# A first-stage LayerNorm issued in three steps over three feed-forward chunks instead of in one

## The chip, the cores and the metric

The kernel runs on the 8 cores of one Trainium2 chip. Each core computes one of the 8 sequences of the batch, with the same program and its own data. The metric is the device time in microseconds (us) of the slowest core.

Engines are named as the profile names them: PE is TensorE (its weight loads are shown apart, as PEld), DVE is VectorE, ACT is ScalarE, POOL is GpSimd, SP is the engine that issues most loads.

## The reference

One encoder layer on x of shape (8, 4096, 1024), float32:

```python
m = hybrid_mixer(x, ...)                 # 12 heads of dilated window attention || a conv module; @ w_out
x = layer_norm(ALPHA * x + m, ln1_g, ln1_b)          # ALPHA = 2 ** 0.25
h = x @ w_ffn_in                                     # (1024, 2 * 2816)
gate, up = split(h)
gate = depthwise_conv(gate, width 3)                 # over positions
f = (silu(gate) * up) @ w_ffn_out                    # (2816, 1024)
x = layer_norm(ALPHA * x + f, ln2_g, ln2_b)
```

`layer_norm` takes mean and variance over the 1024 features of a position and applies a gain and a bias.

## The kernel before, in words

The kernel works in stages divided by barriers. The first ones project the input and compute the mixer into a DRAM tensor `mixTd`. The last one, from about 1359 us to the end, is the one that the change touches. It holds everything behind the mixer: the product with `w_out`, the first LayerNorm, the gated feed-forward and the second LayerNorm.

**Two interleaved streams.** The 4096 positions are 32 tiles of 128. The first stream makes a tile j of the LayerNorm's output and its transpose, in four functions:

- `s1_A1` (L844): loads of the mixer's tile and of x on SP's queue, then 16 matmuls with `w_out` into two PSUM banks (L858).
- `s1_A2` (L863): `layer_norm` (L810). DVE adds the scaled x to the two banks (L813, L816); ACT reads the sum twice for the sum and the sum of squares (L819, L820); DVE makes mean and variance in three operations on 128x1 (L822, L823, L824); ACT takes the square root (L826), for which another activation table is loaded than for Silu; DVE takes the reciprocal (L827) and makes three passes over 128x1024 (L828, L830, L831). Behind it stand the store of the result to DRAM on POOL's queue (L871) and ACT's conversion to bf16 (L874).
- `s1_B1` (L877): 8 PE transposes of the bf16 tile (L885).
- `s1_B2` (L890): one DVE copy of the transposes into `x1T` (L895).

The second stream is `stage2(g)` (L905), for g = 0 to 7, over a group of four tiles (512 positions). It has 22 chunks of 128 hidden features, and then the product with `w_ffn_out` (L998, 176 matmuls) with the second LayerNorm of each of its tiles (`ln2`). A chunk issues, on three engines:

- PE: 8 gate matmuls (L926), 8 matmuls of two columns for the neighbouring positions (L931), 8 up matmuls (L936).
- ACT: copies the gate bank (L943, e0), scales the same bank (L947, e2), and after DVE's two operations takes Silu (L957, e5).
- DVE: copies the two border columns (L944, e1), adds the two neighbour taps (L950 and L953, e3 and e4), and multiplies with the up bank into `aT` (L959, e6).

Gate and up share a ring of three PSUM banks (3, 4, 5). So the up matmuls of a chunk wait for e2 of the chunk before, and the gate matmuls of a chunk wait for e6 of two chunks before. The two-column result has one bank (7), and its matmuls wait for e1 of the chunk before.

**What sets the order.** `P.op` appends an instruction to the list of its engine; each engine works through its list strictly in that order, and waits on semaphores where an operand comes from another engine. The program order is therefore written by hand. After the instructions of chunk c, `stage2` calls the hook of c, if there is one: for the four tiles j = 4g+5 to 4g+8 (i = 0 to 3) the hooks are A1 at chunk 5i, A2 at 5i+1, B1 at 5i+3 and B2 at 5i+4. The tiles 0 to 4 are made one after the other ahead of `stage2(0)` (L1006), and the last group has no hooks, so 27 tiles are hooked: four in each of groups 0 to 5, three in group 6.

Whatever a hook appends for an engine stands behind chunk c's last instruction and ahead of chunk c+1's first one on that engine.

Of the kernel before, what the change touches and what calls it, by code (L numbers as in the profile page):

```python
# [183 lines left out]
def build(debug=False, stop_after="C"):  # L184
# [22 lines left out]
    with contextlib.ExitStack() as st:  # L207
# [567 lines left out]
        with contextlib.ExitStack() as stD:  # L775
# [33 lines left out]

            def layer_norm(banks, resid, resid_dep, gcol, bcol, out_t, out_free, extra_deps):  # L810
                yi, y, yfree = y_r.get()
                si, stt, sfree = st_r.get()
                a0a = P.op("dve", lambda e: e.scalar_tensor_tensor(  # L813
                    out=y[:, 0:512], in0=resid[:, 0:512], scalar=ALPHA, in1=bank(banks[0]),
                    op0=ALU.mult, op1=ALU.add), [resid_dep, yfree, extra_deps])
                a0 = P.op("dve", lambda e: e.scalar_tensor_tensor(  # L816
                    out=y[:, 512:1024], in0=resid[:, 512:1024], scalar=ALPHA, in1=bank(banks[1]),
                    op0=ALU.mult, op1=ALU.add), [resid_dep, yfree, extra_deps, a0a])
                a1 = P.op("act", lambda e: e.activation(out=junk[:], in_=y[:], func=AF.Copy, accum_out=stt[:, 0:1]), [a0, sfree, junk_last[0]])  # L819
                a2 = P.op("act", lambda e: e.activation(out=junk[:], in_=y[:], func=AF.Square, accum_out=stt[:, 1:2]), [a0, a1])  # L820
                junk_last[0] = a2
                b0 = P.op("dve", lambda e: e.tensor_scalar_mul(out=stt[:, 2:3], in0=stt[:, 0:1], scalar1=1.0 / D), [a1])  # L822
                b1 = P.op("dve", lambda e: e.tensor_tensor(out=stt[:, 3:4], in0=stt[:, 2:3], in1=stt[:, 2:3], op=ALU.mult), [b0])  # L823
                b2 = P.op("dve", lambda e: e.scalar_tensor_tensor(out=stt[:, 4:5], in0=stt[:, 1:2], scalar=1.0 / D, in1=stt[:, 3:4],  # L824
                                                                  op0=ALU.mult, op1=ALU.subtract), [b1, a2])
                b3 = P.op("act", lambda e: e.activation(out=stt[:, 5:6], in_=stt[:, 4:5], func=AF.Sqrt, bias=epsT[:], scale=1.0), [b2, c_eps])  # L826
                b4 = P.op("dve", lambda e: e.reciprocal(out=stt[:, 6:7], in_=stt[:, 5:6]), [b3])  # L827
                n0 = P.op("dve", lambda e: e.tensor_scalar(out=y[:], in0=y[:], scalar1=stt[:, 2:3], scalar2=stt[:, 6:7],  # L828
                                                           op0=ALU.subtract, op1=ALU.mult), [b4, a2])
                n1 = P.op("dve", lambda e: e.tensor_tensor(out=y[:], in0=y[:], in1=bcv[:, gcol * D:(gcol + 1) * D], op=ALU.mult), [n0, ld_bc])  # L830
                n2 = P.op("dve", lambda e: e.tensor_tensor(out=out_t[:], in0=y[:], in1=bcv[:, bcol * D:(bcol + 1) * D], op=ALU.add), [n1, out_free])  # L831
                y_r.release(yi, [n2])
                st_r.release(si, [n0])
                return (a0a, a0), n2
# [29 lines left out]
            def s1_A2(j):  # L864
                ri_, xr, ldx, bi_, b, mm = s1a.pop(j)
                fi, x1f, ffree = x1f_r.get()
                a0, n2 = layer_norm(b, xr, ldx, 0, 1, x1f, ffree, [mm])
# [205 lines left out]
```

How the kernel before makes its waits and increments, by code:

```python
            def body(e):  # L122
                waited = {}
                for o in ops:
                    need = {}
                    for d in o.deps:
                        if d.eng == "pe" and o.eng == "pe" and not d.is_dma:
                            continue
                        sem, val = d.sigval
                        k = id(sem)
                        if k not in need or need[k][1] < val:
                            need[k] = (sem, val)
                    for k, (sem, val) in need.items():
                        if waited.get(k, 0) >= val:
                            continue
                        waited[k] = val
                        e.wait_ge(sem, val)
                    inst = o.fn(e)
                    if o.needed:
                        sem, val = o.sigval
                        inst.then_inc(sem, o.ninc)
                if engname == "sp":
                    need = {}
                    for d in final_waits:
                        sem, val = d.sigval
                        k = id(sem)
                        if k not in need or need[k][1] < val:
                            need[k] = (sem, val)
                    for k, (sem, val) in need.items():
                        if waited.get(k, 0) >= val:
                            continue
                        waited[k] = val
                        e.wait_ge(sem, val)
```

## Time and profile before

| | |
|---|---|
| median of 3 runs | 2937.51 us (2934.75 to 3029.48) |
| the profiled execution | 2934.02 us, its slowest core's span 2932.3 us |
| spans of the 8 cores in it | 2918.9 to 2932.3 us, granted TensorE clock 0.791 to 0.796 |
| PE busy | 2282.9 us (78%) |
| DVE busy | 1345.2 us (46%) |
| ACT busy | 1260.4 us (43%) |
| chain that ended last, by engine | PE 57%, ACT 14%, DVE 13%, issue 10%, DMA 3% |

The profile is that of the slowest core of one execution. Busy shares are averages over the stages. The chain that ended last is followed back from the last instruction, at each step to what released it or to the instruction before it on its engine. The granted clock is a share of TensorE's full rate of 2.4 GHz; 0.50 is 1.2 GHz. A row of the timeline gives the start, the length, the engine and the line; where several instructions were merged, x8 is their count, and the length of merged matmuls includes the tail of the last one. A number in brackets at its end is the engine's idle time before it.

### The profile page before, as it was taken

How to read it: one execution, taken by the hardware profiler on the slowest of the kernel's cores; microseconds unless marked ns; L12 is line 12 of the kernel's file. 1: busy time of each engine (PE TensorE's matmuls, PEld its weight loads, DVE VectorE, ACT ScalarE, POOL GpSimd, SP SyncE). 2: the span in 40 equal slices, each digit the busy share in tenths (PEclk: the TensorE clock that was granted, in tenths of full speed). 3: DMA queues.
4: the chain of work that ended last, by engine and by line, in shares of the span. 5: the costliest groups of instructions: out<-in, count | busy, mean ns of one | idle time of the engine just before them, and what ended most of it. 6: DMA issues, size and time to landing. Idle time of an engine off the chain costs nothing.

```text
span 2932.3 us, 37295 instructions; the slowest of 8 cores (2918.9 to 2932.3 us)
## 1 busy us (share of the span) xinstructions
PE 2282.9 (78%) x11968; PEld 1063.3 (36%) x11968; DVE 1345.2 (46%) x2445; ACT 1260.4 (43%) x1851; POOL 470.4 (16%) x471
## 2 busy tenths in 40 slices
PE   2999999858879888783476878678688786687997
PEld 1545444333424434331233333333333333333443
DVE  2444432416445454452354544554545545444464
ACT  1333333444665656652243343443433434434342
POOL 7000000045545545342000000000000000000000
PEclk9999999955555555555688988889889898888998
DMA  7233320095555534006232332333323323333331
GB/s 172 94 123 108 108 81 12 15 207 94 124 98 105 122 55 131 17 1 127 98 119 84 130 115 104 114 113 108 108 78 134 119 99 114 104 115 104 109 132 70
DMA packets 231309, 298.22 MB, mean 102 GB/s; under 512 B 88528, under 2 KB 176720, under 8 KB 228688
## 3 DMA queue, kind: packets, MB, share of 16 engines
q1 hardware_dynamic: 170672, 237.11, 25.7%
q0 software_dynamic: 60448, 58.73, 9.9%
q8 instruction: 102, 1.67, 0.2%
q14 instruction: 87, 0.71, 0.1%
HBM read 253.85 MB, written 78.64 MB: 113 GB/s over the span
## 4 chain that ended last, share of the span: by engine, by line
PE 57%; ACT 14%; DVE 13%; issue 10%; DMA 3%; POOL 1%; DVEq 1%; ACTq 0%; another core or an unknown queue 0%; SPq 0%; POOLq 0%
PE ps L998 11%; PE ps L641 10%; PE ps L370 9%; PE ps L683 8%; PE ps L926 4%; PE ps L496 4%; PE ps L858 4%; PE ps L936 3%; DVE d_tt L950 3%; DVE d_tt L953 3%; ACT d_tt L947 2%; ACT c_dsh L722 2%; ACT d_ss L957 2%; DVE d_y L830 2%; DMA u_win_b<-w_in 2%
## 5 line engine op out<-in xcount | busy, mean ns | idle before, releaser
L936 PE MATMUL ps<-d_x1T,d_wb 128*128 128x512 bf16 x1408 | 379.5, 418 | 50.8 <-ACT d_tt L947 50.8
L655 ACT ACTIVATE c_pt<-ps 128x384 bf16<-128x384 f32 (+2 forms) x384 | 283.0, 741 | 255.0 <-PE ps L641 254.6
L641 PE MATMUL ps<-c_qt,c_kt 64*128 64x192 bf16 (+2 forms) x1416 | 367.8, 397 | 25.2 <-DMA c_kt<-KTd 25.2
L683 PE MATMUL ps<-c_pt,c_v 128*128 128x192 bf16 (+2 forms) x1416 | 287.8, 352 | 123.3 <-POOL c_pt L664 42.1
L926 PE MATMUL ps<-d_x1T,d_wb 128*128 128x512 bf16 x1408 | 338.6, 384 | 32.6 <-DVE d_gext L944 32.5
L998 PE MATMUL ps<-d_wfo_b,d_aT 128*128 128x512 bf16 x1408 | 321.6, 393 | 30.7 <-DVE d_aT L959 30.7
L370 PE MATMUL ps<-u_win_b,a_xT 128*128 128x512 bf16 (+1 forms) x1280 | 269.8, 372 | 8.7 <-DMA u_win_b<-w_in 8.7
L664 POOL TENSOR_TENSOR c_pt<-c_pt,s_mstd 128x960 bf16<-128x960 bf16 (+1 forms) x109 | 222.4, 2048 | 197.3 <-ACT c_pt L655 197.2
L683 PEld LDWEIGHTS ps<-c_pt,c_v 128*128 128x128 bf16 x1416 | 135.5, 127 | 314.9 <-issue 293.0
L704 DVE TENSOR_TENSOR c_acc<-ps,c_acc 128x256 f32<-128x256 f32 (+1 forms) x288 | 217.8, 757 | 59.4 <-PE ps L683 53.4
L819 ACT ACTIVATE d_junk<-d_y 128x1024 bf16<-128x1024 f32 x64 | 67.6, 1057 | 392.4 <-DVE d_y L816 359.9
L957 ACT ACTIVATE d_ss<-d_tt 128x512 f32<-128x512 f32 x176 | 110.8, 630 | 273.5 <-DVE d_tt L953 273.1
L931 PE MATMUL ps<-d_xh,d_wb 128*128 128x2 bf16 x1408 | 60.6, 164 | 206.0 <-DVE d_gext L944 205.6
L998 PEld LDWEIGHTS ps<-d_wfo_b,d_aT 128*128 128x128 bf16 x1408 | 141.2, 101 | 211.1 <-issue 56.2
L959 DVE TENSOR_TENSOR d_aT<-ps,d_ss 128x512 bf16<-128x512 f32 x176 | 121.8, 692 | 203.6 <-ACT d_ss L957 188.1
L926 PEld LDWEIGHTS ps<-d_x1T,d_wb 128*128 128x128 bf16 x1408 | 134.0, 98 | 206.0 <-issue 60.2
L936 PEld LDWEIGHTS ps<-d_x1T,d_wb 128*128 128x128 bf16 x1408 | 133.7, 104 | 205.6 <-issue 101.6
L641 PEld LDWEIGHTS ps<-c_qt,c_kt 64*128 64x128 bf16 x1416 | 142.7, 134 | 162.1 <-issue 130.5
L950 DVE SCALAR_TENSOR_TENSOR d_tt<-d_gext,s_pp,d_tt 128x512 f32<-128x512 f32 x176 | 132.3, 752 | 131.4 <-ACT d_tt L947 127.4
L370 PEld LDWEIGHTS ps<-u_win_b,a_xT 128*128 128x128 bf16 x1280 | 127.8, 101 | 143.6 <-issue 29.2
L664 DVE TENSOR_TENSOR c_pt<-c_pt,s_mstd 128x960 bf16<-128x960 bf16 (+1 forms) x83 | 68.7, 828 | 212.9 <-ACT c_pt L655 212.8
L931 PEld LDWEIGHTS ps<-d_xh,d_wb 128*128 128x128 bf16 x1408 | 59.6, 98 | 256.3 <-issue 223.5
(120 smaller groups left out, 2555.4 us busy)
## 6 DMA issues: line engine op xcount, KB each, us to landing
d_wb<-wfis SPq DMA_DIRECT2D x176, 512.0 KB, 3.3
a_xf<-x SPq DMA_DIRECT2D x32, 512.0 KB, 5.9
d_xr<-x SPq DMA_DIRECT2D x32, 512.0 KB, 5.3
x1d<-d_x1f POOLq DMA_DIRECT2D x32, 512.0 KB, 2.9
d_x1r<-x1d SPq DMA_DIRECT2D x32, 512.0 KB, 4.9
out<-d_ot POOLq DMA_DIRECT2D x32, 512.0 KB, 2.9
Vd<-a_vt SPq DMA_DIRECT2D x32, 384.0 KB, 2.4
c_v<-Vd SPq DMA_DIRECT2D x6, 2048.0 KB, 20.4
```

What stands on the lines that cost most here:

```text
L370: mm = P.op("pe", lambda e, b=b, dc=dc, k=k, cg=cg, ncol=ncol, xT=xT: e.matmul(bank(b, ncol), lhsT=xT[:, dc, k * 128:(k + 1) * 128], rhs=w ...
L641: mm = P.op("pe", lambda e, sb_=sb_, col=col, n=n, kv=kv, qv=qv: e.matmul(ps[:, sb_ * 512 + col: sb_ * 512 + col + n], lhsT=kv, rhs=qv, st ...
L655: ex = P.op("act", lambda e, pt=pt, sb_=sb_, ncol=ncol, c0=c0: e.activation(out=pt[:, c0:c0 + ncol], in_=ps[:, sb_ * 512 + c0: sb_ * 512 + ...
L664: mo = P.op(("pool" if ((ci % 7) % 2) == 0 else "dve"), lambda e, pt=pt, mk=mk, ncol=ncol, c0=c0: e.tensor_tensor(out=pt[:, c0:c0 + ncol], ...
L683: pvm = P.op("pe", lambda e, ob=ob, vv=vv, pt=pt, col=col, n=n, o0=qlo - ch["M0"], k=k: e.matmul(ps[:, ob * 512 + o0: ob * 512 + o0 + n], ...
L704: ev = P.op("dve", lambda e, av=av, ob=ob, nq=nq: e.tensor_tensor(out=av, in0=ps[:, ob * 512: ob * 512 + nq], in1=av, op=ALU.add), [pvm, a ...
L926: mg = P.op("pe", lambda e, dc=dc, wb=wb, hb=hb: e.matmul(bank(hb), lhsT=wb[:, dc, 0:128], rhs=x1T[:, dc, :], start=(dc == 0), stop=(dc == ...
L936: mu = P.op("pe", lambda e, dc=dc, wb=wb, ub_=ub_: e.matmul(bank(ub_), lhsT=wb[:, dc, 128:256], rhs=x1T[:, dc, :], start=(dc == 0), stop=( ...
L950: e3 = P.op("dve", lambda e, tt_=tt_, gext=gext, c=c: e.scalar_tensor_tensor(out=tt_[:], in0=gext[:, 0:512], scalar=pp[:, 72 + c * 3: 72 + ...
L957: e5 = P.op("act", lambda e, ss=ss, tt_=tt_: e.activation(out=ss[:], in_=tt_[:], func=AF.Silu), [e4, sfree])
L959: e6 = P.op("dve", lambda e, ss=ss, ub_=ub_, c=c: e.tensor_tensor(out=aT[:, c, :], in0=bank(ub_), in1=ss[:], op=ALU.mult), [e5, mu, aT_fre ...
L998: mm = P.op("pe", lambda e, half=half, c=c, k=k, b_=b_: e.matmul(bank(b_), lhsT=aT[:, c, k * 128:(k + 1) * 128], rhs=wfo_b[:, c, half * 51 ...
```

## The change

`layer_norm` is cut into three closures: step 1 (the two additions and the two ACT passes), step 2 (three small DVE operations and the square root), step 3 (reciprocal, three DVE passes). `layer_norm` itself calls them one after the other, so the second LayerNorm and the five tiles ahead of the first group keep their order. For the hooked tiles, `s1_A2` becomes `s1_A2a` (step 1), `s1_A2b` (step 2) and `s1_A2c` (step 3, the store and the bf16 conversion), at the chunks 5i+1, 5i+2 and 5i+3. B1 moves from 5i+3 to 5i+4, and B2 from 5i+4 to 5i+5, where it stands ahead of the next tile's A1. A chunk can now have several hooks. The operations and their sizes stay as they are.

```diff
@@ -807,31 +807,52 @@
             out_stores = []
             x1_stores = {}
 
+            def layer_norm_steps(banks, resid, resid_dep, gcol, bcol, extra_deps):
+                stx = {}
+
+                def step1():
+                    yi, y, yfree = y_r.get()
+                    si, stt, sfree = st_r.get()
+                    a0a = P.op("dve", lambda e: e.scalar_tensor_tensor(
+                        out=y[:, 0:512], in0=resid[:, 0:512], scalar=ALPHA, in1=bank(banks[0]),
+                        op0=ALU.mult, op1=ALU.add), [resid_dep, yfree, extra_deps])
+                    a0 = P.op("dve", lambda e: e.scalar_tensor_tensor(
+                        out=y[:, 512:1024], in0=resid[:, 512:1024], scalar=ALPHA, in1=bank(banks[1]),
+                        op0=ALU.mult, op1=ALU.add), [resid_dep, yfree, extra_deps, a0a])
+                    a1 = P.op("act", lambda e: e.activation(out=junk[:], in_=y[:], func=AF.Copy, accum_out=stt[:, 0:1]), [a0, sfree, junk_last[0]])
+                    a2 = P.op("act", lambda e: e.activation(out=junk[:], in_=y[:], func=AF.Square, accum_out=stt[:, 1:2]), [a0, a1])
+                    junk_last[0] = a2
+                    stx.update(yi=yi, y=y, si=si, stt=stt, a1=a1, a2=a2)
+                    return (a0a, a0)
+
+                def step2():
+                    stt, a1, a2 = stx["stt"], stx["a1"], stx["a2"]
+                    b0 = P.op("dve", lambda e: e.tensor_scalar_mul(out=stt[:, 2:3], in0=stt[:, 0:1], scalar1=1.0 / D), [a1])
+                    b1 = P.op("dve", lambda e: e.tensor_tensor(out=stt[:, 3:4], in0=stt[:, 2:3], in1=stt[:, 2:3], op=ALU.mult), [b0])
+                    b2 = P.op("dve", lambda e: e.scalar_tensor_tensor(out=stt[:, 4:5], in0=stt[:, 1:2], scalar=1.0 / D, in1=stt[:, 3:4],
+                                                                      op0=ALU.mult, op1=ALU.subtract), [b1, a2])
+                    b3 = P.op("act", lambda e: e.activation(out=stt[:, 5:6], in_=stt[:, 4:5], func=AF.Sqrt, bias=epsT[:], scale=1.0), [b2, c_eps])
+                    stx["b3"] = b3
+
+                def step3(out_t, out_free):
+                    stt, y, a2, b3 = stx["stt"], stx["y"], stx["a2"], stx["b3"]
+                    b4 = P.op("dve", lambda e: e.reciprocal(out=stt[:, 6:7], in_=stt[:, 5:6]), [b3])
+                    n0 = P.op("dve", lambda e: e.tensor_scalar(out=y[:], in0=y[:], scalar1=stt[:, 2:3], scalar2=stt[:, 6:7],
+                                                               op0=ALU.subtract, op1=ALU.mult), [b4, a2])
+                    n1 = P.op("dve", lambda e: e.tensor_tensor(out=y[:], in0=y[:], in1=bcv[:, gcol * D:(gcol + 1) * D], op=ALU.mult), [n0, ld_bc])
+                    n2 = P.op("dve", lambda e: e.tensor_tensor(out=out_t[:], in0=y[:], in1=bcv[:, bcol * D:(bcol + 1) * D], op=ALU.add), [n1, out_free])
+                    y_r.release(stx["yi"], [n2])
+                    st_r.release(stx["si"], [n0])
+                    return n2
+
+                return step1, step2, step3
+
             def layer_norm(banks, resid, resid_dep, gcol, bcol, out_t, out_free, extra_deps):
...
+                s1_, s2_, s3_ = layer_norm_steps(banks, resid, resid_dep, gcol, bcol, extra_deps)
+                a0 = s1_()
+                s2_()
+                n2 = s3_(out_t, out_free)
+                return a0, n2
 
             NSLOT = 3
             slot_free = [None] * NSLOT
@@ -861,19 +882,35 @@
                 mx_r.release(mi, [mm])
                 s1a[j] = (ri_, xr, ldx, bi_, b, mm)
 
-            def s1_A2(j):
+            s1ln = {}
+
+            def s1_A2a(j):
                 ri_, xr, ldx, bi_, b, mm = s1a.pop(j)
-                fi, x1f, ffree = x1f_r.get()
-                a0, n2 = layer_norm(b, xr, ldx, 0, 1, x1f, ffree, [mm])
+                st1, st2, st3 = layer_norm_steps(b, xr, ldx, 0, 1, [mm])
+                a0 = st1()
                 mf_r.release(bi_[0], [a0[0]])
                 mf_r.release(bi_[1], [a0[1]])
                 xr_r.release(ri_, [a0[1]])
+                s1ln[j] = (st2, st3)
+
+            def s1_A2b(j):
+                s1ln[j][0]()
+
+            def s1_A2c(j):
+                st3 = s1ln.pop(j)[1]
+                fi, x1f, ffree = x1f_r.get()
+                n2 = st3(x1f, ffree)
                 x1s = P.dma(lambda e: e.dma_start(out=x1d.ap()[j * 128:(j + 1) * 128, :], in_=x1f[:]), [n2], semkey="x1s%d" % fi, eng=STQ)
                 x1_stores[j] = x1s
                 bi2, x1b, bbfree = x1b_r.get()
                 cb = P.op("act", lambda e: e.activation(out=x1b[:], in_=x1f[:], func=AF.Copy), [n2, bbfree])
                 x1f_r.release(fi, [x1s, cb])
                 s1st[j] = (bi2, x1b, cb)
+
+            def s1_A2(j):
+                s1_A2a(j)
+                s1_A2b(j)
+                s1_A2c(j)
 
             def s1_B1(j):
                 bi2, x1b, cb = s1st.pop(j)
@@ -908,10 +945,8 @@
                 hooks = {}
                 for i, j in enumerate(range(4 * g + 5, 4 * g + 9)):
                     if j < NT:
-                        hooks[5 * i] = (s1_A1, j)
-                        hooks[5 * i + 1] = (s1_A2, j)
-                        hooks[5 * i + 3] = (s1_B1, j)
-                        hooks[5 * i + 4] = (s1_B2, j)
+                        for off, fn in ((0, s1_A1), (1, s1_A2a), (2, s1_A2b), (3, s1_A2c), (4, s1_B1), (5, s1_B2)):
+                            hooks.setdefault(5 * i + off, []).append((fn, j))
                 x1T_rd = []
                 a_w = []
                 for c in range(NFC):
@@ -962,8 +997,8 @@
                     h_r.release(hi, [e0, e2])
                     h_r.release(ui_, [e6])
                     a_w.append(e6)
-                    if c in hooks:
-                        hooks[c][0](hooks[c][1])
+                    for fn, jj in hooks.get(c, []):
+                        fn(jj)
                 slot_free[g % NSLOT] = x1T_rd
                 last_mm = None
                 pend = None
```

## Rows read from the trace of the kernel before

**Rows 1.** The page of the profile, its first line: span, cores.
```profile
span 2932.3 us, 37295 instructions; the slowest of 8 cores (2918.9 to 2932.3 us)
```

**Rows 2.** Busy us of each engine in windows (start:end, length); PEclk, DMA share, GB/s last.
```profile
1451.00:2916.00 1465.00, 1143.90 (x6285) 519.93 (x6282) 720.84 (x1256) 585.72 (x915) 33.71 (x71) 0.89 0.32 109
```

**Rows 3.** Instructions grouped, 1451 to 2916 us: busy us, mean ns | idle before.
```profile
L957 ACT ACT_TABLE_LOAD x35 | 44.9, 1283 | 85.8 <-DVE d_tt L953 85.8
...
L813 DVE SCALAR_TENSOR_TENSOR d_y<-d_xr,ps 128x512 f32<-128x512 f32 x27 | 18.3, 677 | 0.0
```

**Rows 4.** Timeline (start, length, engine, line, idle before), an undisturbed chunk of tile group 4.
```profile
2324.86 1.89 PE L926 MATMUL ps<-d_x1T,d_wb 128*128 128x512 bf16 x8 [0.87 <-DVE d_gext L944]
...
2327.42 0.58 ACT L943 ACTIVATE d_gext<-ps 128x512 f32<-128x512 f32 x1
...
2327.89 0.77 ACT L947 ACTIVATE d_tt<-ps,s_pp 128x512 f32<-128x512 f32 x1
...
2328.52 1.89 PE L926 MATMUL ps<-d_x1T,d_wb 128*128 128x512 bf16 x8
...
2330.53 0.63 ACT L957 ACTIVATE d_ss<-d_tt 128x512 f32<-128x512 f32 x1 [1.87 <-DVE d_tt L953]
2331.07 0.58 ACT L943 ACTIVATE d_gext<-ps 128x512 f32<-128x512 f32 x1
```

**Rows 5.** Timeline of the same core, the LayerNorm of one hooked tile.
```profile
2303.05 0.60 ACT L943 ACTIVATE d_gext<-ps 128x512 f32<-128x512 f32 x1 [2.48 <-PE ps L926]
...
2306.18 0.63 ACT L957 ACTIVATE d_ss<-d_tt 128x512 f32<-128x512 f32 x1 [1.87 <-DVE d_tt L953]
...
2307.59 0.68 DVE L813 SCALAR_TENSOR_TENSOR d_y<-d_xr,ps 128x512 f32<-128x512 f32 x1
...
2310.42 0.15 DVE L822 TENSOR_SCALAR d_stt<-d_stt 128x1 f32<-128x1 f32 x1 [1.35 <-ACT d_junk L819]
2310.67 0.16 DVE L823 TENSOR_TENSOR d_stt<-d_stt 128x1 f32<-128x1 f32 x1
...
2311.65 0.16 DVE L824 SCALAR_TENSOR_TENSOR d_stt<-d_stt 128x1 f32<-128x1 f32 x1 [0.82 <-ACT d_junk L820]
...
2313.19 0.29 ACT L826 ACTIVATE d_stt<-d_stt,s_epsT 128x1 f32<-128x1 f32 x1
2313.58 0.16 DVE L827 RECIPROCAL d_stt<-d_stt 128x1 f32<-128x1 f32 x1 [1.77 <-ACT d_stt L826]
...
2318.81 0.58 ACT L943 ACTIVATE d_gext<-ps 128x512 f32<-128x512 f32 x1
...
2323.76 0.58 ACT L943 ACTIVATE d_gext<-ps 128x512 f32<-128x512 f32 x1
...
2332.17 3.62 PE L858 MATMUL ps<-s_wout_b,d_mx 128*128 128x512 bf16 x16
...
2337.61 0.60 ACT L943 ACTIVATE d_gext<-ps 128x512 f32<-128x512 f32 x1 [2.48 <-PE ps L926]
```

**Rows 6.** Windows around two pauses of TensorE: within them, and after the second.
```profile
2050.00:2056.00 6.00, 0.35 (x8) 0.30 (x8) 3.50 (x5) 1.98 (x3) 0.38 (x1) 0.51 0.15 62
1984.50:1988.30 3.80, 0.14 (x1) 0.00 (x0) 2.40 (x5) 1.07 (x2) 0.00 (x0) 1.00 0.00 0
1989.00:1992.00 3.00, 3.00 (x8) 1.06 (x7) 0.00 (x0) 0.00 (x0) 0.00 (x0) 0.50 0.00 0
```

**Rows 7.** Timeline of the restart after the prologue, chunk 0 of group 0.
```profile
1449.12 1.06 ACT L874 ACTIVATE d_x1b<-d_x1f 128x1024 bf16<-128x1024 f32 x1 [4.06 <-DVE d_x1f L831]
...
1450.42 1.01 PE L885 MATMUL ps<-s_ident,d_x1b 128*128 128x128 bf16 x8 [10.14 <-ACT d_x1b L874]
...
1454.95 0.60 ACT L943 ACTIVATE d_gext<-ps 128x512 f32<-128x512 f32 x1 [4.77 <-PE ps L926]
...
1462.70 0.60 ACT L943 ACTIVATE d_gext<-ps 128x512 f32<-128x512 f32 x1 [2.68 <-PE ps L926]
```

More of the change, by code:

```diff
@@ L808, in build @@
             x1_stores = {}
-            def layer_norm(banks, resid, resid_dep, gcol, bcol, out_t, out_free, extra_deps):
[L811 to L834, printed above, removed]
```

## The prediction

> **What bounds the kernel now.** The profiled core spans 2932.3 us [rows 1]; its execution took 2934.0 us, 3.5 below the median of the three runs. I sum against 2934.0 and add the 3.5 at the end.
>
> I read the windows first. From the first chunk of group 0 on, 1465 us are left; PE is busy for 1144 of them, DVE for 721, ACT for 586 [rows 2]. No engine is full, so the order and the waits decide. The grouped rows give the count of what is moved: 27 hooked tiles (L813 on `d_xr` x27), and 35 loads of Silu's table [rows 3].
>
> Then the timeline of an undisturbed chunk. ACT starts e0 at 2327.42 and the next chunk's e0 at 2331.07: 3.65 us. PE starts gate matmuls at 2324.86 and again at 2328.52: 3.66 us [rows 4]. ACT and DVE are far from full, but they make a ring: e0, e2, e3, e4, e5 wait for one another, and ACT's next e0 stands behind e5 in its list. So a chunk costs 3.65 us by the ring and 3.66 us by PE, and **neither can catch up on the other**. Whatever is put into the ring lengthens it by its full latency.
>
> Last the hooked tile [rows 5]. From e0 to e0, over five chunks, it takes 2337.61 - 2303.05 = 34.56 us:
> - five plain chunks, 5 x 3.65 = 18.3
> - the LayerNorm block: e5 starts at 2306.18 and the next e0 at 2318.81, 12.63 us, where a plain chunk has 2331.07 - 2330.53 = 0.54 [rows 4]: 12.1 inserted
> - Silu's table after the square root: e0 2318.81 to e0 2323.76 is 4.95, so 1.3 more than plain
> - A1: its 16 matmuls start at 2332.17; the e0 behind them comes 6.54 after the e0 of 2331.07, so 2.9 of their 3.6 are exposed. PE had a small lead.
>
> **The change, part by part.** Operations, sizes and table loads stay the same; only places change. The two loads of A1 on SP's queue stay where they were. The store (L871) on POOL's queue comes two chunks later, with nothing urgent behind it; its reader is the second LayerNorm of the next group, tens of chunks on: 0. If that cover were gone, the tail of a group would wait for it. The prologue and the second LayerNorm keep their order: 0. B2's DVE copy stood, and stands, in a chunk whose ring waits for A1 anyway; the next group needs the last one only two chunks later: 0, at most its own length (0.7 us) once a group.
>
> Each step pays an entry. DVE's hooked work starts 1.41 us after e5 (2306.18 to 2307.59), because e6 stands ahead of it [rows 5]; ACT would have gone on after 0.54. So every step whose ACT part waits for its own DVE part costs 0.87 before it has done anything.
>
> - Step 1 (5i+1): e5 to L824, which waited for the second ACT pass, 2311.65 - 2306.18 = 5.47; less 0.54: **4.9**.
> - Step 2 (5i+2): entry 1.41; L822 to L823 0.25, and the same again to L824; L824 to the square root, its table load between, 2313.19 - 2311.65 = 1.54; the root 0.29 [rows 5] and a few hundredths. 3.77, less 0.54: **3.2**. Two small operations that had lain beside the second ACT pass are now on the ring.
> - Step 3 (5i+3): entry 1.41; from the reciprocal to ACT's next e0, past the bf16 conversion, 2318.81 - 2313.58 = 5.23 [rows 5]. 6.64, less 0.54: **6.1**. Silu's table (1.3) stays as before.
>
> 4.9 + 3.2 + 6.1 = 14.2 against 12.1: **+2.1 a tile, 27 x 2.1 = 57 us**. What waits behind: on ACT the next e0 and e2, and so PE's up matmuls.
>
> B1 moves closer to what it waits for. Before, it stood two chunks behind the conversion and did not wait. Now it stands behind the up matmuls of chunk 5i+4, one chunk behind step 3. Those can run 1.25 + 0.15 us after e0 of 5i+3 (its e0 and e2 take 2327.42 to 2328.66 [rows 4]) and take about 1.7; the conversion ends about 3.65 + 1.3 + 6.1 = 11 us after that e0. So PE stands still for nearly 8 us, ahead of B1 and the gate matmuls of 5i+5.
>
> What does such a pause cost? The granted clock was 0.51 from 2050 to 2056, in the long pause of the present block. After a pause of only 3.8 us (1984.5 to 1988.3, clock still 1.00) it was 0.50 from 1989 to 1992 with PE fully busy [rows 6]: 1.2 GHz after the restart. The same sequence as B1, gate, up, A1 stands at the start of group 0: conversion at 1449.12, transposes at 1450.42 after an idle 10.14, e0 at 1454.95, next e0 at 1462.70 [rows 7]. The conversion is 1.06 long, so the e0 of 5i+4 starts at most 1.06 after it, and the e0 of 5i+5 5.83 after it: 4.8, against 3.65 plain: **+1.1**. At the full rate it would cost nothing (bound 0). If the low rate lasts as briefly as in [rows 6], 0.8. 27 x 0.8 to 1.1 = **22 to 30 us**.
>
> A1 then finds PE without a lead. [rows 7] give 7.75 us from e0 to e0, against 6.54 now: +1.2; with the up matmuls already at the full rate it is 3.65 + 3.6 = 7.3, +0.7. 20 of the 27 tiles have a next A1 behind them in their group: **14 to 24 us**.
>
> **Sum:** 57 + 22 to 30 + 14 to 24 = 93 to 111; I take 102. 2934 + 102 = 3036, with 3.5 to the median **about 3039 us**.
>
> **The rivals.**
>
> *The clock stays up* (three steps instead of one block leave shorter pauses, and the one ahead of B1 might not count). Then B1 and A1 cost about nothing more and 57 is left: 2937.5 + 57 = 2995. For it: the pauses within steps 1 and 2 are below 3 us. Against it: 8 us ahead of B1, and a fall after 3.8 [rows 6]. 18%.
>
> *The steps hide: faster.* The place is the ring of ACT and DVE; the price is what PE's lead covers. If PE entered every step a full chunk (3.65) ahead of need and won that back in between, 4.9, 3.2 and 7.4 would shrink to 1.3, 0 and 3.7, and A1 would show 3.6: 8.6 a tile against 12.1 + 1.3 + 2.9 = 16.3, so 27 x 7.7 = 208 less, 2730 us. To break even 102 / 27 = 3.8 us a tile must be covered, so the ring would have to run 0.75 us a chunk faster than PE. For it: ACT and DVE are under half busy [rows 2], and one block of 12 us is more than any lead can cover. Against it: 3.65 against 3.66 [rows 4]. 9%, a third of it in part only (within 2%).
>
> *The low clock spreads.* Between step 1 and A1 PE now works in short pieces. If the clock stays at 1.2 GHz through A1, its matmuls cost up to 3.6 more (20 x 3.6 = 72), and a chunk of PE at that rate (2 x 3.66 = 7.3) exceeds the 3.65 + 3.2 of step 2's chunk by 0.4 (27 x 0.4 = 11): 3039 + 83 = 3122. Against it: the pause of 3.8 us itself still shows 1.00, and the rate was back after some 3.5 us of work [rows 6]. 11%. The Trainium skill (TensorE: Matmul & The Clock Gate, "A second HAM failure mode: psum-queue depth-cycling") describes just this: frequent small pauses between groups of matmuls, waiting for PSUM, let the clock swing between its two levels. By that rule the result is this rival's 3122, not 3039.
>
> **How the numbers follow.** The forecast has 62%. A change of 2% is 59 us (below 2879, above 2996), about what a measurement of this kernel tells from none. Slower by more: forecast 62, spreading clock 11, and 7 of the 18 of the clock that stays up, which lies on the bound: 80%. Within: the other 11 and 3 of the hidden steps: 14%. Faster: 6%. The range takes in the case of the clock that stays up, with some 10 us below it for entries that overlap better than I read, and above the forecast its upper bound with part of the spreading clock: 2985 to 3080. Most of the 11 and the 9 are left out.
>
> **What would show it.** In the profile after: between e5 and the next e0 about 5.5, 3.8 and 6.6 us in the three chunks of a tile where one had 12.6; L885 waiting for L874 in nearly all hooked tiles, with a pause of PE near 8 us before it and a clock of 0.50 behind it; a tile's period near 38.3 us in place of 34.6; equal busy times of DVE and ACT. L885 without a wait, or plain chunks under 3.5 us, would prove the ring's price wrong. The forecast fails if e0 doesn't wait for the hooked ACT work, or if PE's lead grows between tiles.

## The result, and the profile after

The changed kernel takes 3018.95 us (median; fastest 3015.51) against 2936.7 before: 82 us more, ratio 1.028 (95% interval 1.027 to 1.029). Times and ratios here and below are those of undisturbed runs, where a run with a die at a lowered clock could be told apart.

The page of the profile after, its first lines (busy us, share of the span, instructions):

```profile
span 3017.5 us, 37065 instructions; the slowest of 8 cores (3001.9 to 3017.5 us)
...
PE 2312.6 (77%) x11792; PEld 1078.2 (36%) x11968; DVE 1343.9 (45%) x2445; ACT 1263.0 (42%) x1851; POOL 470.8 (16%) x471
```

The busy times stand where they stood (DVE 1343.9 against 1345.2, ACT 1263.0 against 1260.4): no work was added, the time went into waiting.

The timeline of the kernel after, one hooked tile (start, length, engine, line, idle before), the counterpart of [rows 5]; L978 is e0 (L943 before), L992 is Silu, L879 is A1:

```profile
2323.71 0.60 ACT L978 ACTIVATE d_gext<-ps 128x512 f32<-128x512 f32 x1 [3.34 <-PE ps L961]
...
2326.84 0.63 ACT L992 ACTIVATE d_ss<-d_tt 128x512 f32<-128x512 f32 x1 [1.87 <-DVE d_tt L988]
...
2328.25 0.68 DVE L816 SCALAR_TENSOR_TENSOR d_y<-d_xr,ps 128x512 f32<-128x512 f32 x1
...
2332.12 0.58 ACT L978 ACTIVATE d_gext<-ps 128x512 f32<-128x512 f32 x1
...
2335.61 0.63 ACT L992 ACTIVATE d_ss<-d_tt 128x512 f32<-128x512 f32 x1 [2.25 <-DVE d_tt L988]
...
2337.02 0.14 DVE L830 TENSOR_SCALAR d_stt<-d_stt 128x1 f32<-128x1 f32 x1
...
2339.27 0.58 ACT L978 ACTIVATE d_gext<-ps 128x512 f32<-128x512 f32 x1
...
2345.08 0.15 DVE L839 RECIPROCAL d_stt<-d_stt 128x1 f32<-128x1 f32 x1
...
2349.93 0.58 ACT L978 ACTIVATE d_gext<-ps 128x512 f32<-128x512 f32 x1
...
2350.17 1.01 PE L922 MATMUL ps<-s_ident,d_x1b 128*128 128x128 bf16 x8 [7.62 <-ACT d_x1b L906]
...
2354.39 0.60 ACT L978 ACTIVATE d_gext<-ps 128x512 f32<-128x512 f32 x1 [0.71 <-PE ps L961]
...
2361.50 0.60 ACT L978 ACTIVATE d_gext<-ps 128x512 f32<-128x512 f32 x1 [3.34 <-PE ps L961]
```

From e0 to e0 the five chunks are 8.41, 7.15, 10.66, 4.46 and 7.11 us, 37.8 together, where [rows 5] had 34.56. Over the 27 hooked tiles, and the 20 A1 chunks that follow one (all e0 starts of the slowest core, averaged by their place in the tile):

| chunk | before | after |
|---|---|---|
| the three chunks that hold the LayerNorm | 15.45 + 4.98 + 3.68 = 24.11 | 8.46 + 6.86 + 10.68 = 26.00 |
| the chunk before the next A1 | 3.67 | 4.59 |
| A1's chunk | 6.65 | 7.12 |

27 x 1.89 = 51, 27 x 0.92 = 25, 20 x 0.47 = 9; and the last hooked chunk of a group lost B2's overhang, 3.97 to 3.67 us, 6 x 0.3 = 2 less. The sum is 83, and 82 us were measured: nothing of size is left.

The transposes in the grouped rows (x count, busy us, mean ns | idle before), of the kernel before and then of the one after:

```profile
L885 PE MATMUL ps<-s_ident,d_x1b 128*128 128x128 bf16 x221 | 22.2, 258 | 0.0
```

```profile
L922 PE MATMUL ps<-s_ident,d_x1b 128*128 128x128 bf16 x224 | 28.4, 306 | 216.3 <-ACT d_x1b L906 216.3
```

Before, the hooked ones waited for nothing. Now PE stands still for 216 us ahead of 28 groups of eight. One of the 28 is the last tile of the prologue, which waits 10.15 us here and 10.14 before; the 27 hooked ones wait 7.62 or 7.63 each (one 7.98). The windows around that pause, in the kernel after (PEclk is the third number from the end):

```profile
2342.50:2350.00 7.50, 0.05 (x1) 0.00 (x0) 4.09 (x6) 2.82 (x4) 0.53 (x1) 0.80 0.19 70
2350.00:2353.00 3.00, 2.61 (x12) 1.60 (x14) 1.50 (x2) 1.18 (x3) 0.00 (x0) 0.50 0.45 180
```

The clock falls within the pause (0.80 on average) and is 0.50 for the transposes and gate matmuls that follow.

### The profile page after: what moved, and what is told of

Read it like the earlier page. It is cut to its first block, busy times and chain, and to the rows that moved or that the text cites. A ratio compares the mean times of both kernels' runs of the same rounds, so it can differ in the third digit from the quotient of the medians.

```text
span 3017.5 us, 37065 instructions; the slowest of 8 cores (3001.9 to 3017.5 us)
## 1 busy us (share of the span) xinstructions
PE 2312.6 (77%) x11792; PEld 1078.2 (36%) x11968; DVE 1343.9 (45%) x2445; ACT 1263.0 (42%) x1851; POOL 470.8 (16%) x471
## 4 chain that ended last, share of the span: by engine, by line
PE 55%; ACT 15%; DVE 15%; issue 10%; DMA 3%; POOL 1%; DVEq 1%; ACTq 0%; another core or an unknown queue 0%; SPq 0%; POOLq 0%
PE ps L1033 11%; PE ps L641 10%; PE ps L370 9%; PE ps L683 8%; PE ps L961 5%; PE ps L496 4%; PE ps L879 3%; DVE d_tt L985 3%; DVE d_tt L988 3%; ACT d_tt L982 3%; ACT d_ss L992 2%; ACT c_dsh L722 2%; DVE d_y L842 2%; ACT d_gext L978 2%; PE ps L971 2%
## 5 line engine op out<-in xcount | busy, mean ns | idle before, releaser
L971 PE MATMUL ps<-d_x1T,d_wb 128*128 128x512 bf16 x1352 | 367.8, 415 | 110.7 <-ACT d_tt L982 106.0
L961 PE MATMUL ps<-d_x1T,d_wb 128*128 128x512 bf16 x1384 | 374.9, 417 | 20.2 <-DVE d_gext L979 15.9
L370 PE MATMUL ps<-u_win_b,a_xT 128*128 128x512 bf16 (+1 forms) x1248 | 263.4, 372 | 11.4 <-DMA u_win_b<-w_in 9.0
L922 PE MATMUL ps<-s_ident,d_x1b 128*128 128x128 bf16 x256 | 32.4, 306 | 261.1 <-ACT d_x1b L906 261.1
L971 PEld LDWEIGHTS ps<-d_x1T,d_wb 128*128 128x128 bf16 x1408 | 133.1, 103 | 260.4 <-issue 154.8
L961 PEld LDWEIGHTS ps<-d_x1T,d_wb 128*128 128x128 bf16 x1408 | 145.6, 106 | 222.2 <-issue 93.8
L992 ACT ACTIVATE d_ss<-d_tt 128x512 f32<-128x512 f32 x176 | 110.8, 629 | 268.5 <-DVE d_tt L988 268.1
L903 POOL DMA_DIRECT2D x1d<-d_x1f x32 | 17.1, 533 | 974.9 <-DVE d_gext L979 887.7
```

Source lines behind the costliest of these rows:

```text
L370: mm = P.op("pe", lambda e, b=b, dc=dc, k=k, cg=cg, ncol=ncol, xT=xT: e.matmul(bank(b, ncol), lhsT=xT[:, dc, k * 128:(k + 1) * 128], rhs=w ...
L961: mg = P.op("pe", lambda e, dc=dc, wb=wb, hb=hb: e.matmul(bank(hb), lhsT=wb[:, dc, 0:128], rhs=x1T[:, dc, :], start=(dc == 0), stop=(dc == ...
L971: mu = P.op("pe", lambda e, dc=dc, wb=wb, ub_=ub_: e.matmul(bank(ub_), lhsT=wb[:, dc, 128:256], rhs=x1T[:, dc, :], start=(dc == 0), stop=( ...
L992: e5 = P.op("act", lambda e, ss=ss, tt_=tt_: e.activation(out=ss[:], in_=tt_[:], func=AF.Silu), [e4, sfree])
```

## The experiments

The theory on trial has two parts: a ring of ACT and DVE, into which each step puts its latency plus an entry; and a pause of PE ahead of B1, paid by the clock behind it. In each diff the changed kernel is the one above unless it says otherwise.

### One part alone: only B1 and B2 moved

```diff
-for off, fn in ((0, s1_A1), (1, s1_A2a), (2, s1_A2b), (3, s1_A2c), (4, s1_B1), (5, s1_B2)):
+for off, fn in ((0, s1_A1), (1, s1_A2), (4, s1_B1), (5, s1_B2)):
```

> The LayerNorm in one block at 5i+1, as before the change; only the moves of B1 (to 5i+4) and B2 (to 5i+5) are kept. Theory: the transposes waited for nothing before and wait for nothing here, so this is the kernel before, 2935 to 2938 us (one DVE copy a group leaves an unfilled chunk, 7 x 0.3 us less); ratio 1.00. Rival (moving B1 and B2 past a chunk costs by itself, B2 now ahead of A1's chunk): 2950 us or more.

Measured: 2958 us, ratio 1.008 (1.005 to 1.011). This is the rival's number: the move costs 23 us by itself, though no hooked transpose waits. The block is as before (15.46), but A1's chunk is 6.99 in place of 6.65, and the chunks 5i+3 and 5i+4 are 4.09 and 3.99 on average in place of 3.68 and 3.67: in ten of the 27 tiles they are 4.77 and 4.2 to 4.7, with gate and up matmuls at the low clock; in nearly all others 3.66. 27 x (0.41 + 0.32) + 20 x 0.34 = 27, less the 2 us of the last chunk: 25, which is the 23 measured. A1's part I can explain: one chunk ahead of A1 the transposes take 0.45 us of PE's lead (A1's chunk is 6.98 where it was 6.53, in tiles without a low clock), where two chunks ahead of it they fell into time in which PE waited for a bank ([rows 4]: 0.87 idle). Why the low clock reaches into more chunks when the transposes don't stand behind the up matmuls of 5i+3 is not settled.

### One part alone: the block unsplit, but one chunk ahead of B1

```diff
+for off, fn in ((0, s1_A1), (3, s1_A2), (4, s1_B1), (5, s1_B2)):
```

> The LayerNorm in one block, but at 5i+3, with B1 at 5i+4 and B2 at 5i+5: nothing is split, only B1 is put one chunk behind what it waits for. Theory: block as before (15.4 us from e0 to e0), transposes wait about 7 us and restart at the low clock: 27 x 0.8 to 1.1 for B1 and 20 x 0.6 for A1 without a lead, 33 to 41 us more than before, 2970 to 2978 us, ratio 1.011 to 1.014. Rival (all 82 us come from the split): 2937 us. Rival (they come from B1's place alone): 3019 us.

Measured: 2936.1 and 2937.6 us, so as before (2934.0 to 2935.5 beside them); the expectation failed, and the number is that of the rival by which all 82 us come from the split. Its timeline (L978 is e0, L922 the transposes), and the window behind the pause:

```profile
1927.60 0.58 ACT L978 ACTIVATE d_gext<-ps 128x512 f32<-128x512 f32 x1
...
1942.98 0.58 ACT L978 ACTIVATE d_gext<-ps 128x512 f32<-128x512 f32 x1
...
1943.22 1.01 PE L922 MATMUL ps<-s_ident,d_x1b 128*128 128x128 bf16 x8 [10.16 <-ACT d_x1b L906]
...
1947.94 0.58 ACT L978 ACTIVATE d_gext<-ps 128x512 f32<-128x512 f32 x1
```

```profile
1943.20:1946.50 3.30, 3.28 (x14) 1.71 (x15) 1.50 (x2) 1.42 (x3) 0.00 (x0) 0.50 0.41 164
```

The pause is longer than in the changed kernel (10.16 us) and the clock behind it is 0.50, as expected. But the chunk is 4.96 us, which is what it is anyway: Silu's table is loaded in it. **The low clock was paid under the table load**: the gate matmuls took some 3 us where they take 1.7 at the full rate, and the next e0 still started as soon as ACT was free, without a wait. I read this from the timeline; no run moves the table load alone. In the changed kernel the square root stands a chunk earlier, so the load does too, and B1's chunk has no cover left. So, by this reading, B1's price is that of the low clock where no 1.3 us of table load stand beside it.

### B1 and B2 a chunk later

```diff
+for off, fn in ((0, s1_A1), (1, s1_A2a), (2, s1_A2b), (3, s1_A2c), (5, s1_B1), (6, s1_B2)):
```

> The changed kernel (3019 us against 2937 before) with B1 and B2 one chunk later (5i+5 and 5i+6), so that the transposes stand a full chunk behind the conversion, as they did before the change. Theory (ring of ACT and DVE plus B1's pause): the pause of 7.6 us ahead of the transposes goes, the chunk from 5i+4 to 5i+5 falls from 4.5 to 4.8 us to 3.7, and PE has some lead again at A1 (7.1 down to between 6.5 and 7.1): 27 x 0.9 = 25 and up to 20 x 0.6 = 11 less, 2983 to 2994 us, ratio to before 1.016 to 1.020. The three steps keep their spacings of 8.4, 6.8 and 10.7 us. Rival (it is the three shorter pauses, or the split alone, that cost the 82 us): no less than 3010 us.

Measured: 3008 us, ratio 1.025 (1.023 to 1.027): 11 less, not 25 to 36, and 2 us from the rival's bound. The chunk behind step 3 is 3.66, as expected; but the transposes now stand with A1, whose chunk is 7.36 on average and up to 8.29 where the low clock reaches A1's matmuls, and the first step's chunk went from 8.46 to 8.88, since B2's copy (0.69 us) now stands ahead of its additions. The low clock comes after the pauses of step 3 in this order too (0.57 granted from 2374.2 to 2377.0, at gate matmuls behind a pause of 2.8 us, ahead of the transposes); only what it hits was moved.

### Two steps in place of three

```diff
+for off, fn in ((0, s1_A1), (1, s1_A2a), (1, s1_A2b), (3, s1_A2c), (4, s1_B1), (5, s1_B2)):
```

> The changed kernel with steps 1 and 2 in one hook (5i+1), step 3 still at 5i+3: one entry into the ring less. Theory (an entry costs 0.87 us because ACT waits for DVE behind e6, and the two small operations lie beside ACT's second pass again): chunks of 10.5 + 3.7 in place of 8.4 + 6.8, 27 x 1.1 = 30 us less than with three steps, about 2989 us, ratio 1.018. Rival (what costs is the place of step 3 and B1, not the count of steps): 3019 us. Rival (the longer first step makes a longer pause of PE and lowers its clock): above 3019 us.

Measured: 2945.7 us, ratio 1.004 (1.002 to 1.005). The direction is right, the size is not: 73 less, not 30. One tile in its timeline (e0, and the transposes), and three windows in it:

```profile
1922.58 0.60 ACT L978 ACTIVATE d_gext<-ps 128x512 f32<-128x512 f32 x1 [2.37 <-PE ps L961]
...
1932.92 0.58 ACT L978 ACTIVATE d_gext<-ps 128x512 f32<-128x512 f32 x1
...
1937.88 0.58 ACT L978 ACTIVATE d_gext<-ps 128x512 f32<-128x512 f32 x1
...
1947.26 0.58 ACT L978 ACTIVATE d_gext<-ps 128x512 f32<-128x512 f32 x1
...
1947.50 0.61 PE L922 MATMUL ps<-s_ident,d_x1b 128*128 128x128 bf16 x8 [3.00 <-ACT d_x1b L906]
```

```profile
1939.00:1942.00 3.00, 3.00 (x8) 1.05 (x9) 1.71 (x3) 0.75 (x2) 0.00 (x0) 0.50 0.48 175
1944.00:1947.00 3.00, 0.49 (x3) 0.00 (x0) 2.10 (x3) 0.70 (x1) 0.26 (x1) 1.00 0.34 97
1947.50:1951.00 3.50, 3.42 (x29) 1.97 (x31) 1.50 (x2) 1.63 (x4) 0.00 (x0) 1.00 0.41 163
```

The chunks 10.34 + 4.96 + 9.38 average 24.70 over all tiles, 1.30 less than the three steps: 27 x 1.3 = 35, where 1.1 a tile was expected for an entry and the two small operations. (Against the one block, 24.11, the second step costs only 0.6 a tile; the third costs 1.3.) The rest is the other term: B1's chunk is 3.67 and A1's 6.43, 27 x 0.92 + 20 x 0.69 = 39 less. The low clock came earlier, at gate matmuls that nobody was waiting for (1939 to 1942), and it was over at the pause ahead of B1, which is 3.00 us instead of 7.62 and leaves the clock at 1.00. That one merge took away both terms is an interplay of pauses that I had not seen coming.

### The pause filled

27 x 24, then 27 x 34 matmuls whose result nobody reads, ahead of B1 in the changed kernel, so that only PE's pause changes:

```diff
 ti, tb, tfree = tp_r.get()
+if j >= 5:
+    for _ in range(24):          # then 34
+        P.op("pe", lambda e: e.matmul(bank(tb), lhsT=wout_b[:, 0, 0:128], rhs=wout_b[:, 0, 0:512],
+                                      start=True, stop=True), [tfree])
```

> The changed kernel (3019 us) with 24 matmuls of 128x512 that nobody reads put ahead of each hooked B1, in the pause of 7.6 us in which PE waits for the conversion (they add work and change nothing in the order). Theory (the pause costs by the clock after it, not by the wait): the clock stays at 1.00, the transposes and the gate matmuls run at the full rate, the chunk behind B1 falls from 4.4 to 4.8 us to 3.66, and A1's chunk from 7.11 to 6.12, as in the kernel with two steps: 27 x 0.95 + 20 x 1.0 = 45 us less, about 2974 us, ratio 1.013, for 27 x 24 = 648 matmuls more. Rival (the wait for the conversion itself delays the ring): 3019 us. Rival (more matmuls lengthen the kernel): above 3019 us.

Measured with 24: about 3006 us, ratio 1.023 (1.021 to 1.026), 13 less. B1's chunk is 4.06 on average, A1's 7.25. The filling took 5.3 us and left a last pause of 2.4, and in 23 of the 27 tiles the gate matmuls behind it ran wholly or partly at the low clock again (2.8 to 3.6 us for 8, in place of 1.9; 0.50 granted from 2140.8 to 2143.8). The expectation of 2974 failed. This left two readings, so the pause was filled to its end:

> As the kernel with the filled pause, but 34 matmuls in place of 24: 7.3 us of work in a pause of 7.6, where 24 left a last pause of 2.4 us, after which the clock was often low again. Theory (the term of B1 and A1 is the low clock behind the pause): with the pause filled to its end the chunk behind B1 is 3.66 in nearly all tiles and A1's chunk 6.12, about 45 us below the changed kernel, 2974 us, ratio 1.013. Rival (the low clock is set by the shorter pauses of the steps before, and comes however B1's pause is filled): chunks of 4.3 and 7.1 remain, about 3005 us, ratio 1.023.

Measured with 34: 2973.7 us, ratio 1.012 (1.010 to 1.014). Its timeline (L922 the filling, L926 the transposes, L982 e0), and two windows, in the filling and behind it:

```profile
1915.49 0.58 ACT L982 ACTIVATE d_gext<-ps 128x512 f32<-128x512 f32 x1
...
1919.27 7.50 PE L922 MATMUL ps<-s_wout_b 128*128 128x512 bf16 x34
...
1926.15 0.58 ACT L982 ACTIVATE d_gext<-ps 128x512 f32<-128x512 f32 x1
...
1926.61 0.61 PE L926 MATMUL ps<-s_ident,d_x1b 128*128 128x128 bf16 x8
...
1929.81 0.58 ACT L982 ACTIVATE d_gext<-ps 128x512 f32<-128x512 f32 x1
...
1936.15 0.60 ACT L982 ACTIVATE d_gext<-ps 128x512 f32<-128x512 f32 x1 [2.59 <-PE ps L965]
```

```profile
1919.00:1926.00 7.00, 7.00 (x34) 3.18 (x33) 4.10 (x6) 2.31 (x3) 0.36 (x1) 1.00 0.24 75
1926.60:1930.60 4.00, 4.00 (x33) 2.21 (x32) 2.03 (x3) 2.13 (x5) 0.00 (x0) 1.00 0.32 131
```

The clock stays at 1.00; B1's chunk is 3.66 in every tile and A1's 6.15 on average. 27 x 0.93 + 20 x 0.97 = 45 us: as forecast. **918 more matmuls make the kernel 45 us faster.** This is the cleanest measure of what the low clock costs, and it shows that waiting for the conversion costs nothing by itself. It is more than the 25 + 9 us by which these chunks had grown, since A1's chunk falls below that of the kernel before (6.15 against 6.65). The three steps' chunks are 26.00 as in the changed kernel: what remains above the kernel before is theirs.

### DVE's part ahead of e6

Only the place where the hooks are called, inside the chunk; first with the block of the kernel before, then with the three steps:

```diff
 e5 = P.op("act", ... Silu ...)
+for fn, jj in hooks.get(c, []):
+    fn(jj)
 e6 = P.op("dve", ...)
-for fn, jj in hooks.get(c, []):
-    fn(jj)
```

> The order of the kernel before (LayerNorm in one block at 5i+1), but DVE's hooked work is issued ahead of e6 instead of behind it, so it can start when e4 ends. Theory (an entry costs 1.41 - 0.54 us because DVE first waits for e5 and makes e6): the block shortens by some 1.4 us, from 15.4 to about 14.0 us from e0 to e0, 27 x 1.4 = 38 us less than before, about 2899 us, ratio 0.987. Rival (e6 late by the whole block holds back PE's gate matmuls and with them the ring): 2937 us or more. Rival (the entry is hidden): 2937 us.

Measured: 2888.1 us, ratio 0.983 (0.981 to 0.985). The block's chunk is 13.85 in place of 15.45: 27 x 1.6 = 43, of 49 measured; the rest is in chunks without the block, 2 us of it in the last chunk of a group. The timeline of one tile (L816 is DVE's first addition, L992 Silu):

```profile
2310.23 0.68 DVE L816 SCALAR_TENSOR_TENSOR d_y<-d_xr,ps 128x512 f32<-128x512 f32 x1
...
2310.41 0.63 ACT L992 ACTIVATE d_ss<-d_tt 128x512 f32<-128x512 f32 x1 [1.87 <-DVE d_tt L988]
```

DVE starts 0.18 us ahead of e5, where it started 1.41 behind it in [rows 5]: 1.59 us, the whole gain. That is more than an entry of 0.87, because DVE's first addition now also runs beside Silu, in the 0.54 us that even a plain chunk pays, and starts 0.18 before it. So the run shows that the wait behind e6 lies on the path; it does not measure 0.87 by itself.

> The changed kernel (three steps) with each step's DVE work issued ahead of e6. Theory (the split costs by its entries): each of the three steps loses about 1.4 us, the spacings 8.4, 6.8, 10.7 become 7.0, 5.3, 9.3; 27 x 4.3 = 116 us less, about 2903 us with the low clock behind B1 still paid, ratio 0.988, so near the one block with the same early issue. Rival (the split costs by its three pauses of PE): about 3019 less at most a third of that, above 2980 us.

Measured: 2851.1 us, ratio 0.971 (0.969 to 0.972), 52 us below what was expected. The three chunks are 6.88, 5.33 and 7.80, 20.0 together. The first two came as expected, the third is 1.5 us shorter. The timeline shows why (L839 the reciprocal, then the load of Silu's table, L996 e6, L906 the conversion, L978 e0):

```profile
1928.60 0.58 ACT L978 ACTIVATE d_gext<-ps 128x512 f32<-128x512 f32 x1
...
1933.88 0.58 ACT L978 ACTIVATE d_gext<-ps 128x512 f32<-128x512 f32 x1
...
1936.82 0.15 DVE L839 RECIPROCAL d_stt<-d_stt 128x1 f32<-128x1 f32 x1
1936.98 1.28 ACT L992 ACT_TABLE_LOAD   x1 [1.86 <-DVE d_stt L839]
...
1940.54 0.68 DVE L996 TENSOR_TENSOR d_aT<-ps,d_ss 128x512 bf16<-128x512 f32 x1
1940.72 1.06 ACT L906 ACTIVATE d_x1b<-d_x1f 128x1024 bf16<-128x1024 f32 x1 [1.81 <-DVE d_x1f L843]
...
1941.68 0.58 ACT L978 ACTIVATE d_gext<-ps 128x512 f32<-128x512 f32 x1
```

With step 3's operations ahead of e6, DVE starts the reciprocal at 1936.82 and makes its passes beside the table load of 1936.98; in the changed kernel it waited for the load, for Silu and for e6. **With this one order the verdict on the split turns round**: three steps (20.0) are now 2.5 us a tile cheaper than one block (13.85 + 4.95 + 3.67 = 22.5), where behind e6 they were 1.9 dearer. Over the whole kernel it is 37 us (2851 against 2888), since the three steps still pay for B1's place: B1's chunk is 4.41 and A1's 7.28, against 3.66 and 6.61 with the block.

### Each piece into a gap of the ring

The hooked LayerNorm in nine pieces over ten chunks, a tile every four chunks, with three calls of hooks in a chunk: PE's behind the up matmuls, ACT's between e2 and e5, DVE's between e4 and e6. All operations stay. The diff shows the plan alone; the pieces hold the operations of `layer_norm` as they were: `f_add` the two additions, `f_sum` and `f_sq` ACT's two passes, `f_stat` the three small operations, `f_root` the root, `f_n0` the reciprocal and the first pass, `f_n1` the gain, `f_n2` the bias and the store, `f_cb` the conversion.

```diff
+plan = ((0, "pe", s1_A1), (1, "dve", f_add), (2, "act", f_sum), (3, "act", f_sq), (3, "dve", f_stat),
+        (4, "act", f_root), (4, "dve", f_n0), (5, "dve", f_n1), (6, "dve", f_n2), (7, "act", f_cb),
+        (8, "pe", s1_B1), (9, "dve", s1_B2))
+for i, j in enumerate(range(4 * g + 5, 4 * g + 9)):
+    if j < NT:
+        for off, slot, fn in plan:
+            hooks.setdefault((4 * i + off, slot), []).append((fn, j))
...
```

> The hooked LayerNorm cut into nine pieces over ten chunks, a tile every four chunks, each piece put where its engine stands idle in the ring: ACT's pieces between e2 and e5 (1.87 us idle there), DVE's between e4 and e6 (0.89 us idle), no piece waiting for one issued in the same chunk except the small ones and the root; A1 and B1 on PE as before. All operations stay. Theory (what counts is latency inserted into the ring, not the count of steps nor the work): a group's 22 chunks take 22 x 3.66 for the ring and PE, 4 x (3.45 for A1, 0.46 for B1, about 1.0 for the second table load beside the root, 0.3 for DVE pieces longer than the idle time) and some 4 us at its start, 106 us in place of 142: 27/4 x 36 = 245 us less, about 2690 us, ratio 0.916. Rival (every step costs an entry or a pause, so more steps cost more): above 3019 us. Rival (engines are slowed by each other's work): between 2800 and 2937 us.

Measured: 2637.9 us, ratio 0.898 (0.896 to 0.900). The 22 chunks of a full group take 98.5 to 99.6 us from the first e0 to the last, where they took 142.4 to 143.5 and 106 were expected: the kernel is 52 us below its expectation. The tiles also follow each other at four chunks in place of five, which no run here separates from the places. The plain chunks are 3.66; A1's are mostly 7.25, and the chunk two behind A1's is 4.94 for a group's second tile and 5.53 for its third and fourth. I had taken the 5.53 for the root's; to see:

```diff
 def f_root(j):
-    ... e.activation(out=stt[:, 5:6], in_=stt[:, 4:5], func=AF.Sqrt, bias=epsT[:], scale=1.0) ...
+    ... e.activation(out=stt[:, 5:6], in_=stt[:, 4:5], func=AF.Identity, bias=epsT[:], scale=1.0) ...
```

> The kernel with nine pieces (2638 us); in the hooked tiles the square root is left out (an Identity takes its place, so no second activation table is loaded there; the five tiles ahead of the groups and the second LayerNorm still take roots). Theory: the chunk with the root falls from 5.53 to 3.66 us, 27 x 1.9 = 50 us less, about 2588 us, ratio 0.881; what is left above 3.66 is then A1. Rival (the root's chunk is long by DVE's reciprocal and pass, not by ACT's tables): 2630 us or more.

Measured: 2625 us, ratio 0.893 (0.891 to 0.896), 13 less and not 50. The chunk of 5.53 is still there. The root stands in A1's chunk, where the ring waits for PE anyway; only in a group's last tile, without an A1 beside it, its chunk fell from 4.94 to 3.80 (that of A1's place, not the second tile's of the same length). What makes the chunk of 5.53 long is DVE's list, here in the kernel with the root (L932 is B2's copy, L989 the gain pass, L948 and L951 the two additions, L1068 e6):

```profile
1954.39 0.69 DVE L932 COPY d_x1T<-ps 128x1024 bf16<-128x1024 bf16 x1
1954.99 1.22 DVE L989 TENSOR_TENSOR d_y<-d_y,s_bcv 128x1024 f32<-128x1024 f32 x1
1956.12 0.68 DVE L948 SCALAR_TENSOR_TENSOR d_y<-d_xr,ps 128x512 f32<-128x512 f32 x1
...
1957.52 0.68 DVE L1068 TENSOR_TENSOR d_aT<-ps,d_ss 128x512 bf16<-128x512 f32 x1
```

DVE's gain pass of one tile (1.1 us) and both additions of the next (1.4) stand ahead of e6, and for the third and fourth tile B2's copy too (0.6), which I had overlooked. ACT's sum waits for the additions. So the gain pass was moved:

```diff
-(4, "dve", f_n0), (5, "dve", f_n1), (6, "dve", f_n2)
+(4, "dve", f_n0), (4, "dve", f_n1), (6, "dve", f_n2)
```

> The kernel with nine pieces (2638 us) with one piece moved: DVE's gain pass from the chunk 4i+5, where it met the next tile's two additions, to 4i+4, the chunk of the next A1, in which the ring waits for PE for some 3 us. Theory (the chunk of 5.53 us held 1.2 + 1.6 us of DVE pieces where 0.89 stands idle; the root is covered by A1): 5.53 falls to about 4.1 us and A1's chunk stays at 7.25, 20 x 1.4 = 28 us less, about 2610 us, ratio 0.889. Rival (A1's chunk lengthens by what it takes in, because e6 there releases PE's bank): 2638 us or more.

Measured: 2604.0 us, ratio 0.887 (0.884 to 0.889); against the changed kernel 0.887 / 1.028 = 0.863. The chunk of 5.53 is 4.40, where 4.1 was expected: what B2's copy costs is left in it. The same chunk of a group's second tile, which has no copy, fell from 4.94 to 3.80. Together these are 20 x 1.13 = 23 of the 34 us; the rest lies in a group's last chunks (4.11 to 3.66 the largest) and in the passages to the next group (7 us together), which were not in my sum. The stage in one window, the counterpart of [rows 2], and a stretch of its timeline (L948 and L961 are pieces, L1064 Silu, L1048 e0):

```profile
1451.00:2580.00 1129.00, 1065.31 (x6143) 499.77 (x6267) 703.97 (x1252) 577.41 (x915) 33.35 (x71) 0.98 0.43 141
```

```profile
1919.93 0.68 DVE L948 SCALAR_TENSOR_TENSOR d_y<-d_xr,ps 128x512 f32<-128x512 f32 x1
1920.11 0.63 ACT L1064 ACTIVATE d_ss<-d_tt 128x512 f32<-128x512 f32 x1 [1.87 <-DVE d_tt L1058]
...
1920.65 0.58 ACT L1048 ACTIVATE d_gext<-ps 128x512 f32<-128x512 f32 x1
...
1921.79 1.05 ACT L961 ACTIVATE d_junk<-d_y 128x1024 bf16<-128x1024 f32 x1
...
1924.45 0.58 ACT L1048 ACTIVATE d_gext<-ps 128x512 f32<-128x512 f32 x1
```

DVE adds (1919.93) beside Silu, ACT sums (1921.79) beside DVE's taps, and the e0 of the chunk comes 3.80 us after the one before, though the second addition and the whole sum lie in it. PE is busy for 1065 of 1129 us, with the clock at 0.98; before it was 1144 of 1465 at 0.89.

## Why the prediction was right

It forecast 3039 us, by the case that it held likeliest; 3019 came. Step by step:

- **The ring.** Right. Plain chunks are 3.66 in every kernel here, and the time inserted shows up whole.
- **The three steps, +2.1 a tile.** 1.89 measured, 51 us for 57. Step 1 was 4.8 (4.9), step 2 3.2 (3.2), step 3 5.7 without the table (6.1), and the block that they replace 11.8 (12.1). I had read step 3 and the block from the same tile, in which one of DVE's passes started 0.35 us late; in most it doesn't, but in the difference of the two that cancels. The largest part of what is left is step 1: I had ended it at DVE's L824, 5.47 us after e5, but ACT's next e0 waits only for ACT's own second pass and starts 5.28 after e5 (2326.84 to 2332.12 in the timeline after).
- **The entry as the cause.** Shown by both kernels with DVE's work ahead of e6 (1.6 a tile less with the block, 6.0 with the three steps), and supported by two steps in place of three (1.3 a tile less in the steps). Its size, 0.87, no run measures alone: the first two gain by overlap with Silu and the table load too, the third has the small operations in it.
- **B1, +0.8 to 1.1 a tile.** 0.92, in the middle. The pause is 7.6 us where I had nearly 8. That it is paid by the clock, and not by the wait, is shown by the filled pause, 45 us less with 918 more matmuls. The mechanism held, but its condition was not seen whole: in the late block a pause of 10.2 us and the same clock, with the table load beside it, cost nothing, and with two steps the clock was up again in time. With the block and B1 merely moved, 23 us came without any pause ahead of B1. Four of my expectations failed on that (B1 moved alone, the late block, B1 later, the size for two steps), and why the low clock reaches more chunks when B1 is moved alone is open. The Trainium skill (TensorE: Matmul & The Clock Gate, "HAM oscillation — how this bites in real kernels") tells of a kernel in which the wait for a DMA between two groups of matmuls returned the engine to its low rate each time, and advises to restructure such a loop so that the engine stays warm. The filled pause agrees, 2974 against 3019 us.
- **A1, +0.7 to 1.2 for 20 tiles.** 0.47: the term that was most off, 9 us for 14 to 24. I took the up matmuls behind the restart at the low clock, as at the start of group 0; mostly only the gate matmuls were, and the kernel before had some A1 chunks of 7.1 itself, which my one tile (6.54) did not show.
- **B2, at nothing.** It saved 2 us.

51 + 25 + 9 - 2 = 83, for a forecast sum of 102: the excess lies in A1 (some 10) and in the three steps (6). Of the rivals, *the clock stays up* would have been 2995; in the filled pause it is 2974, since PE then has a lead of nearly a microsecond at A1 (6.15 against 6.65), which I had set at none. *The low clock spreads* did not happen in the changed kernel (3019, not 3122), but it did, a little, in the one with B1 later. *The steps hide* failed for the reason given, that the ring has nothing to win back; the kernel got faster only with other places for the pieces, ahead of e6 (2851) or in the gaps inside the ring (2604), which no step of the change used, and not by a lead of PE.

## What to carry to other kernels

Before cutting a block into steps, ask on which engine's list each piece stands behind what: a piece that an engine reaches only after waiting for another costs its entry each time, and cutting multiplies the entries. Put each piece where its engine waits anyway (here ACT between e2 and e5, DVE between e4 and e6) and let nobody wait for it before the next chunk; then the same operations cost little: here the kernel fell from 2937 to 2604 us with all of them kept. And of a TensorE pause, ask what follows it and what stands beside that: here the price was in the low clock behind it, where nothing covered it.

## What the runs showed of the hardware

A pause of 7.6 us was followed by a granted clock of 0.50, one of 3.0 us (behind the low clock's end) by 1.00, and one of 2.4 us behind 5.3 us of full work in most tiles by the low clock again (2.8 to 3.6 us for 8 gate matmuls in place of 1.9): from the pause's length alone it could not be told. Matmuls that compute nothing can pay for themselves: 34 of them in a pause of 7.6 us took 0.9 us off each hooked tile, and 1.0 more where another A1 followed.
